# Expert outputs written back to DRAM and gathered by token, in place of a scatter by matmuls in each round

### What does this kernel compute?

```python
def moe_swiglu(x, router, w_gate, w_up, w_down):
    B, S, D = x.shape
    xt = x.reshape(-1, D)
    logits = (xt @ router).astype(jnp.float32)
    top_val, top_idx = lax.top_k(logits, TOP_K)
    gates = jax.nn.softmax(top_val, axis=-1)
    combine = jnp.sum(jax.nn.one_hot(top_idx, N_EXPERTS, dtype=jnp.float32) * gates[..., None], axis=1)
    combine = combine.astype(x.dtype)
    y = jnp.zeros_like(xt)
    for e in range(N_EXPERTS):
        y = y + combine[:, e:e + 1] * swiglu(xt, w_gate[e], w_up[e], w_down[e])
    return y.reshape(B, S, D)
...
        h = layer_norm(DEEPNORM_ALPHA * h + ff, ln_g[i, 1], ln_b[i, 1])
```

### Which lines change?

In every round but the last, the result of the round before goes from PSUM through ScalarE, times the gate, to the tile Y, and from there to the DRAM tensor by_slot, over the rows which that round has read. The tile back, Yh, Yl and the scatter's eight matmuls remain for the last round's result alone. VectorE works out four columns of indices backi: a token's slot, or, where that slot belongs to the last round (slot >= 128 (n - 1)), a row of by_slot that holds zeros. When all rounds but the last are stored, GpSimd multiplies X by ALPHA, gathers 128 rows four times by indirect DMA into Y, and adds each to X; the last layer norm's residual then adds the PSUM banks to X without ALPHA. In the last chunk of a round, one of VectorE's low parts (U_MOE + 4) comes ahead of hidden instead of behind it.

```diff
--- before.py
+++ after.py
@@ -235,6 +235,10 @@
         pick = sb("pick", [P, NT, P], F32, fm)
         ids = sb("ids", [P, 4], F32, fm)
         idi = sb("idi", [P, 4], I32, fm)
+        limit = sb("limit", [P, 1], F32, fm)
+        backs = sb("backs", [P, TOPK * NT], F32, fm)
+        backi = sb("backi", [P, TOPK * NT], I32, fm)
+        Y = sb("Y", [P, D], F32, fm)
         fm.close()
 
 
@@ -300,11 +304,12 @@
         R_dve = Stages(sem("R_dve"), ["rwl", "z", "bf", "ba", "lgT", "lg", "m1", "eq1", "ca", "i1", "oh1", "l2",
                                       "m2", "eq2", "c2", "i2", "oh2", "mask", "far", "at0", "pick0", "pick1", "df", "ov", "ovb",
                                       "ovp", "oa", "pa", "st", "ss", "os", "sl", "si", "td0", "td1", "sm", "p1", "p2",
-                                      "in", "im", "pi", "ii", "no", "nc", "ni"])
+                                      "in", "im", "pi", "ii", "no", "nc", "ni", "lm", "bm", "bx", "bi"])
         K_pe = Stages(sem("K_pe"), ["x0", "x1"])
         K_act = Stages(sem("K_act"), ["h0", "h1"])
         K_dve = Stages(sem("K_dve"), ["l0", "l1"])
         back_done, yh_done, yl_done, scattered = sem("back_done"), sem("yh_done"), sem("yl_done"), sem("scattered")
+        y_sent, y_landed, y_got, x_scaled, x_summed = (sem(n) for n in ("y_sent", "y_landed", "y_got", "x_scaled", "x_summed"))
 
 
         def cols(w, half, c0):
@@ -562,6 +567,24 @@
                       .then_inc(meta_sent, 16)
             nc.gpsimd.iota(tokens[:], pattern=[[1, SEQ]], base=1, channel_multiplier=0,
                            allow_small_or_imprecise_dtypes=True).then_inc(tokens_done, 1)
+
+
+            pool.wait_ge(sent, 16 * TOPK * NT)
+            pool.wait_ge(K_pe.sem, K_pe.after("x1", 0))
+            pool.wait_ge(R_dve.sem, R_dve.after("bi"))
+            pool.wait_ge(y_landed, ROUNDS - 1)
+            for t in range(NT):
+                nc.gpsimd.tensor_scalar(X[:, t, :], X[:, t, :], ALPHA, None, ALU.mult).then_inc(x_scaled, 1)
+            pool.wait_ge(x_scaled, NT)
+            for k in range(TOPK):
+                for t in range(NT):
+                    at = bass.IndirectOffsetOnAxis(ap=backi[:, k * NT + t:k * NT + t + 1], axis=0)
+                    if k + t:
+                        pool.wait_ge(x_summed, k * NT + t)
+                    nc.gpsimd.indirect_dma_start(out=Y[:], out_offset=None, in_=by_slot, in_offset=at)\
+                      .then_inc(y_got, 16)
+                    pool.wait_ge(y_got, 16 * (k * NT + t + 1))
+                    nc.gpsimd.tensor_tensor(X[:, t, :], X[:, t, :], Y[:], ALU.add).then_inc(x_summed, 1)
 
 
         @block.scalar
@@ -1003,11 +1026,15 @@
                     nc.scalar.activation(xeh[:, 4 * half:4 * half + 4, :].rearrange("p k s -> p (k s)"), ps[:, half, :],
                                          ACT.Copy).then_inc(K_act.sem, 1)
 
-            def output_hi(r):
-                act.wait_ge(scattered, r + 1)
+            def output(r, final=False):
                 act.wait_ge(unit_used, units(U_MOE + 5, FC * r + FC - 1))
-                nc.scalar.activation(Yh[:], ps[:, 2:4, :].rearrange("p b n -> p (b n)"), ACT.Copy,
+                nc.scalar.activation(Yh[:] if final else Y[:], ps[:, 2:4, :].rearrange("p b n -> p (b n)"), ACT.Copy,
                                      scale=meta[:, ds(r, 1), 0:1].rearrange("p a b -> p (a b)")).then_inc(yh_done, 1)
+
+            def output_sent(r):
+                output(r)
+                act.wait_ge(yh_done, r + 1)
+                act.dma_start(by_slot[ds(r * P, P), :], Y[:]).then_inc(y_sent, 16)
 
             def chunk(n, gate, turn, before_silu=None, ahead=False):
                 if not ahead:
@@ -1033,6 +1060,9 @@
 
             def round_(r, before_silu=None, ahead=False):
                 chunk(FC * r, units(U_MOE + 1, FC * r), FC * r, before_silu, ahead)
+                if before_silu:
+                    act.wait_ge(y_sent, r * 16)
+                    act.sem_inc(y_landed, 1)
                 with act.Fori(1, FC - 1) as c:
                     chunk(FC * r + c, units(U_MOE - 1, FC * r + c), FC * r + c)
                 last_chunk(FC * r + FC - 1, units(U_MOE - 1, FC * r + FC - 1), FC * r + FC - 1)
@@ -1045,16 +1075,17 @@
             act.wait_ge(meta_in, 16)
             act.wait_ge(R_dve.sem, R_dve.after("ni"))
             n = act.value_load(idi[0:1, 0:1], min_val=NE, max_val=NE + MAX_OVER)
+            with act.Fori(n, ROUNDS):
+                act.sem_inc(y_landed, 1)
             with act.Fori(1, n) as r:
-                round_(r, lambda: output_hi(r - 1))
-            output_hi(n - 1)
+                round_(r, lambda: output_sent(r - 1))
+            output(n - 1, True)
             layer_norm(3)
 
 
         @block.tensor
         def _(pe):
             pe.sem_inc(unit_used, CREDIT)
-            pe.sem_inc(scattered, 1)
             for S in (dense, moe):
                 pe.sem_inc(S["t"], 1)
 
@@ -1677,10 +1708,10 @@
                                                 stop=t == NT - 1)
                 last.then_inc(K_pe.sem, 1)
 
-            def scatter(r, final=False):
-
-                pe.wait_ge(back_done, r + 1)
-                pe.wait_ge(yl_done, r + 1)
+            def scatter():
+
+                pe.wait_ge(back_done, 1)
+                pe.wait_ge(yl_done, 1)
                 for t in range(NT):
                     for half in range(2):
                         w = slice(half * 512, half * 512 + 512)
@@ -1689,7 +1720,7 @@
                                          skip_group_check=True)
                         last = nc.tensor.matmul(o, back[:, t * P:(t + 1) * P], Yl[:, w], start=False, stop=False,
                                                 skip_group_check=True)
-                        if final and t + half < 2:
+                        if t + half < 2:
                             last.then_inc(y_last, 1)
                 last.then_inc(scattered, 1)
 
@@ -1748,8 +1779,8 @@
             pe.wait_ge(R_dve.sem, R_dve.after("ni"))
             n = pe.value_load(idi[0:1, 0:1], min_val=NE, max_val=NE + MAX_OVER)
             with pe.Fori(1, n) as r:
-                round_(r, lambda: scatter(r - 1))
-            scatter(n - 1, True)
+                round_(r, lambda: pe.wait_ge(yh_done, r))
+            scatter()
 
 
         @block.vector
@@ -1783,14 +1814,16 @@
                 def residual(t, h):
                     if t + h == 2:
                         if y_unit is None:
-                            dve.wait_ge(scattered, n + 1)
+                            dve.wait_ge(scattered, 1)
                         else:
                             dve.wait_ge(unit_used, units(y_unit))
                     elif y_unit is None:
                         dve.wait_ge(y_last, 2 * t + h + 1)
                     else:
                         dve.wait_ge(y_done, 3 * k + 2 * t + h + 1)
-                    V.scalar_tensor_tensor(out=X[:, t, columns(h)], in0=X[:, t, columns(h)], scalar=ALPHA,
+                    if y_unit is None and t + h == 0:
+                        dve.wait_ge(x_summed, TOPK * NT)
+                    V.scalar_tensor_tensor(out=X[:, t, columns(h)], in0=X[:, t, columns(h)], scalar=1.0 if y_unit is None else ALPHA,
                                            in1=ps[:, y_banks[t] + h, :], op0=ALU.mult, op1=ALU.add).then_inc(L.sem, 1)
 
                 def statistics(t, h):
@@ -2319,11 +2352,17 @@
                 step("ni", V.tensor_copy(idi[:], ids[:]))
 
 
+                step("lm", V.tensor_scalar(limit[:], ids[:, 0:1], float(P), -float(P), ALU.mult, ALU.add))
+                step("bm", V.tensor_scalar(backs[:], slots[:].rearrange("p k t -> p (k t)"), limit[:], float(P * (ROUNDS - 1)),
+                                           ALU.is_ge, ALU.mult))
+                step("bx", V.tensor_tensor(backs[:], backs[:], slots[:].rearrange("p k t -> p (k t)"), ALU.max))
+                step("bi", V.tensor_copy(backi[:], backs[:]))
+
+
             def output_lo(r):
-                dve.wait_ge(scattered, r + 1)
                 V.tensor_scalar(back[:], tokens[:], meta[:, ds(r, 1), 1:2].rearrange("p a b -> p (a b)"), None,
                                 ALU.is_equal).then_inc(back_done, 1)
-                dve.wait_ge(yh_done, r + 1)
+                dve.wait_ge(yh_done, n)
                 V.scalar_tensor_tensor(out=Yl[:], in0=ps[:, 2:4, :].rearrange("p b n -> p (b n)"),
                                        scalar=meta[:, ds(r, 1), 0:1].rearrange("p a b -> p (a b)"), in1=Yh[:].bitcast(F32),
                                        op0=ALU.mult, op1=ALU.subtract).then_inc(yl_done, 1)
@@ -2345,8 +2384,8 @@
             def last_chunk(n, up, turn):
                 lo(U_MOE + 2, turn)
                 lo(U_MOE + 3, turn)
+                lo(U_MOE + 4, turn)
                 hidden(moe, n, up, hs1, slice(1, 2))
-                lo(U_MOE + 4, turn)
                 hidden_lo(moe, n, hTh2, hTl2, slice(1, 2))
```

(2 more changed lines are left out.)

### What does the profiler show before the change?

How to read it: one execution, slowest core, us unless ns; L and a number is a source line. 1 busy time by engine, 2 the same in 40 slices (tenths; PEclk the granted TensorE clock), 3 DMA queues, 4 the chain that set the end, 5 groups by cost and what they waited for, 6 DMA issues and landing times.

```text
span 1626.3 us, 22500 instructions
## 1 busy us (share of the span) xinstructions
PE 1593.3 (98%) x8342; PEld 1347.3 (83%) x8342; DVE 1250.1 (77%) x976; ACT 1009.5 (62%) x899; POOL 111.5 (7%) x125
## 2 busy tenths in 40 slices
PE   9999999999999998999999999999999999999996
PEld 9899888888888987888888888888888888888884
DVE  6787567545447558987987987987987988988987
ACT  6645564343434554776776776766767767767763
POOL 2487000000000000300000000000000000000000
PEclk9999999999999999999999999999999999999998
DMA  8484147655545534999999999999999999999990
GB/s 292 156 282 133 53 159 245 223 175 194 195 179 190 174 129 153 373 394 386 381 378 343 383 383 334 383 387 338 383 384 332 389 381 332 387 386 329 388 389 26
DMA packets 204828, 467.61 MB, mean 288 GB/s; under 512 B 12016, under 2 KB 18416, under 8 KB 204784
## 3 DMA queue, kind: packets, MB, share of 16 engines
q1 hardware_dynamic: 201744, 460.60, 77.8%
q10 hardware_dynamic: 2336, 4.29, 0.8%
q0 software_dynamic: 704, 2.10, 0.3%
HBM read 457.51 MB, written 9.45 MB: 287 GB/s over the span
## 4 chain that ended last, share of the span: by engine, by line
PE 82%; DVE 9%; POOL 4%; issue 3%; ACT 1%; DMA 0%; DVEq 0%; SPq 0%; POOLq 0%; ACTq 0%
PE ps L1063 24%; PE ps L1065 24%; PE ps L1064 23%; DVE w_lo L1766 2%; PE ps L1488 2%; POOL X L530 2%; DVE w_lo_more L1766 2%; POOL ab L525 1%; PE ps L1097 1%; PE ps L1099 1%; PE ps L1100 1%; PE ps L1382 1%; DVE X L1812 1%; DVE X L1809 1%; DVE X L1793 1%
## 5 line engine op out<-in xcount | busy, mean ns | idle before, releaser
L1766 DVE TENSOR_TENSOR w_lo<-raw,w_hi 128x2048 fp32r<-128x2048 f32 x237 | 539.9, 2300 | 120.6 <-ACT w_hi L600 118.7
L600 ACT ACTIVATE w_hi<-raw 128x2048 fp32r<-128x2048 f32 x236 | 448.3, 1913 | 90.0 <-PE ps L1065 42.9
L1766 DVE TENSOR_TENSOR w_lo_more<-raw,w_hi_more 128x2048 fp32r<-128x2048 f32 x191 | 428.8, 2285 | 8.4 <-ACT w_hi_more L600 8.3
L600 ACT ACTIVATE w_hi_more<-raw 128x2048 fp32r<-128x2048 f32 x191 | 358.5, 1909 | 5.1 <-DMA raw<-in_moe_w_down 2.9
L888 ACT ACTIVATE hTh<-ps 128x512 fp32r<-128x512 f32 (+1 forms) x62 | 39.7, 640 | 297.5 <-PE ps L1488 297.5
L1063 PE MATMUL ps<-w_hi,xeh 128*128 128x512 f32 x480 | 187.6, 391 | 3.4 <-DVE xel L2232 2.0
L1065 PE MATMUL ps<-w_hi,xel 128*128 128x512 f32 x480 | 186.8, 389 | 0.0
L1064 PE MATMUL ps<-w_lo,xeh 128*128 128x512 f32 x480 | 186.8, 389 | 0.0
L1063 PE MATMUL ps<-w_hi_more,xeh 128*128 128x512 f32 x416 | 166.5, 400 | 0.0
L1065 PE MATMUL ps<-w_hi_more,xel 128*128 128x512 f32 x416 | 162.4, 390 | 0.0
L1064 PE MATMUL ps<-w_lo_more,xeh 128*128 128x512 f32 x416 | 162.2, 390 | 0.0
(11 more groups left out here) (349 smaller groups left out, 2768.0 us busy)
## 6 DMA issues: line engine op xcount, KB each, us to landing
raw<-in_moe_w_gate SPq DMA_DIRECT2D x112, 1024.0 KB, 7.9
raw<-in_moe_w_up SPq DMA_DIRECT2D x112, 1024.0 KB, 8.1
raw<-in_moe_w_down SPq DMA_DIRECT2D x112, 1024.0 KB, 7.2
raw<-in_gdn_w_in SPq DMA_DIRECT2D x23, 1024.0 KB, 5.9
raw<-in_ffn_w_gate SPq DMA_DIRECT2D x14, 1024.0 KB, 6.0
raw<-in_ffn_w_up SPq DMA_DIRECT2D x14, 1024.0 KB, 5.9
raw<-in_ffn_w_down SPq DMA_DIRECT2D x14, 1024.0 KB, 5.2
raw<-in_sb_w_in SPq DMA_DIRECT2D x12, 1024.0 KB, 5.4
```

Of the source, the lines that this page charges most:

```text
L600: nc.scalar.activation(unit_hi(j), raw_slot(j), ACT.Copy).then_inc(hi_done, 1)
L1766: V.tensor_tensor(unit_lo(j), raw_slot(j), unit_hi(j).bitcast(F32), ALU.subtract).then_inc(lo_done, 1)
```

### What were the times without the change?

| | |
|---|---|
| time, median of 3 runs | 1632.53 us (1628.51 to 1635.25) |
| the profiled execution's own time | 1628.11 us |
| its span | 1626.3 us |
| TensorE busy | 1593.3 us, 98% of the span |
| VectorE busy | 1250.1 us, 77% |
| ScalarE busy | 1009.5 us, 62% |
| GpSimd busy | 111.5 us, 7% |
| DMA | 467.61 MB, mean 288 GB/s |
| TensorE in the chain that ended last | 82% of the span |

### What happened to the run time?

New time over old: 0.9973, so close to no change.

| | before | changed |
|---|---|---|
| time, median of 20 runs each | 1630.88 us (1628.09 to 1635.25) | 1626.27 us (1622.2 to 1630.48) |
| ratio, 95% interval | | 0.9973 (0.9966 to 0.998) |
| the profiled execution's own time | 1628.11 us | 1626.66 us |
| its span | 1626.3 us | 1624.9 us |
| TensorE busy | 1593.3 us | 1585.7 us |

The kernel is faster by 4.6 us, 0.27%, about a third of the 12.7 us that the scatters took. 56 matmuls are gone (8342 before, 8286 after), as meant.

A forecast was written before the change was run, and what follows sets the result against it. The prediction took TensorE to bound the expert rounds: 1632.5 us minus 12.7 us of scatters plus 1 us for GpSimd gave 1620.8 us. It forecast 1620.5 us, with 8 chances in 10 between 1614 and 1631 us.

The forecast's parts named there:

- the likeliest case: Whole kernel: faster by over 0.5%, with chance 0.73; within 0.5% had 0.17, slower by over 0.5% had 0.10.
- The sum itself: Whole kernel: 1632.5 us before, minus 12.7 us for scatters, plus 1 us allowed for GpSimd, gives 1620.8 us.
- Whatever leaves TensorE's queue shortens the kernel one for one.: Eight expert rounds, about 650 to 1607 us: TensorE sets the pace, so its removed work, 12.7 us, is saved in full.
- Eight matmuls of 0.227 us: Rounds 1 to 7: the scatter of the round before goes, 1.8 us each, 12.7 us in seven.
- VectorE ... is not the bound, so I count nothing: Seven rounds: VectorE loses a 0.35 us mask and a 1.28 us remainder each time, counted as no gain.
- The stores fit into the stream: Each round's 0.5 MB store adds about 1.2% of bytes to a 382 GB/s stream and fits, barely.
- 1 us allowed for GpSimd's work: Last round: GpSimd's scale, four gathers and adds fit under its 121 us, at an allowed cost of 1 us.
- The way to slower: Seven rounds: stores, gathers and GpSimd's work make TensorE wait about 3 us each, about 1641 us; slower by over 0.5%: 0.10.

### Why was the prediction wrong?

The time, 1626.27 us, lies inside the range of 1614 to 1631 us, but the likeliest case, faster by over 0.5%, did not come: the gain is 0.27%, and 4.6 us instead of the 10.4 us from 1630.88 to the forecast 1620.5. (The sum itself set out from 1632.5 us, a median of three runs, 1.6 us above the median of twenty.)

The main cause: the eight scatter matmuls of a round had a second use. They stood between the product that VectorE turns into hs and TensorE's transposes of hs, and covered the way over VectorE. With them gone TensorE stands there in every round from 1 to 7: of the 1.81 us that a scatter took 0.87 us came back, so that a round fell from 121.12 to 120.18 us, by 0.94 us. Shown from both sides: with six matmuls of useful work put into the gap the round fell to 119.45 us and the kernel to 1621.49 us (0.9949 of before); with 0.91 us of idle matmuls put there the round stayed at 120.26 us.

Point by point:

- "Whatever leaves TensorE's queue shortens the kernel one for one." This is the step that failed. It was read from a TensorE busy 90.00 of 90.00 us. A full engine says that its work sets the pace, not that each part of it can go: what has left may have been the cover of a wait which shows no row while it is covered. The answer stood in the timeline of before: hs finished at 771.01 + 0.69 = 771.70 us, while the product it came from had started at 770.49. With the scatter's start at 770.72 replaced by the clearing, the transposes could not have begun before about 771.7 us, where one for one needed about 770.9 us. And round 0, which has no scatter, showed the wait itself before the change: its transposes of hs came at 651.03 us, 1.18 us behind the product, after 0.67 us in which TensorE stood for hs.
- Eight matmuls of 0.227 us, 1.81 us a round, 12.7 us in seven: right as the size of what was removed. 7 x 0.87 = 6.1 us of it came back as that wait.
- "VectorE ... is not the bound, so I count nothing": right for what VectorE lost. But what it gained was left out of the sum: four small operations for the gather's indices, 0.8 us, stand in round 0 ahead of an hs that TensorE waits for. That wait grew from 0.19 to 1.02 us, and TensorE's way from the first transposes of hs to the second from 17.17 to 18.02 us, by 0.85 us (read from the traces, not tested by a run). And its short operation on hs has become part of TensorE's path, by its latency and not by its load: VectorE was idle for 0.73 us ahead of it.
- The stores fit into the stream: right. The round was 120.19 us with them taken out, against 120.18 us. In the 10 us from 765 us, with a store under way, the stream moved 395 GB/s. ScalarE's waits for weights grew from 1.0 to 8.7 us, but TensorE in rounds 1 to 6 has no wait for a low part of weights, and without the stores these waits of ScalarE were 16.1 us. Why they grew stays open.
- 1 us allowed for GpSimd's work (it scales X, gathers and adds): the last round became 1.38 us longer than its neighbours (121.56 against 120.18 us). The size is nearly right by luck. The 1 us was read from a stretch, 650 to 750 us, in which TensorE was busy 99.15 of 100 us with GpSimd at work; the 0.85 us missing there are TensorE's two waits for hs, 0.67 and 0.19 us, and so the very kind of wait that the forecast overlooked. In three variants with the same arithmetic the amount was 0.9, 1.0 and 2.25 us. It is not the transfers: with the arithmetic left out and the gathers kept, the last round was 120.19 us. GpSimd's operations on X and VectorE's subtractions hold each other up: these went from 2.28 to as much as 4.50 us, and TensorE waited 0.98 us for one.
- The way to slower, transfers at their ceiling, about 3 us lost a round: did not happen. A round became shorter, and the stores' removal left it where it was.

The account: 12.7 removed - 6.1 back as the wait for hs - 1.4 from GpSimd beside VectorE - 0.85 from the index operations in round 0 = about 4.3 us by the traces, 4.6 us measured (3.3 to 5.5 us). One part of the edit has no run of its own, the low part that moved ahead of hidden in a round's last chunk. TensorE's waits in rounds 1 to 6 are those for hs, and for xel as before (1.8 us in six), so none is left that it could have caused there.

The Trainium skill, "SBUF — State Buffer", section "Who interferes with whom", states that a VectorE instruction with two SBUF inputs contends with a GpSimd instruction that reads SBUF, and calls the port pair that the two share an exclusive lock. The trace agrees: the subtraction reads raw and w_hi, both in SBUF, and rose from 2.28 us to as much as 4.50 us beside an addition that takes 2.4 us when little disturbed, nearly the sum of the two. The same section has ScalarE never waiting in that way, and here its copies of 128x2048 kept their 1.90 to 1.92 us in the same stretch.

### What carries over to other kernels?

Before taking matmuls out of a full TensorE, look at what stands on either side of them: if the one behind needs the result of the one ahead by way of another engine, measure that way (from the product's start to the start of the one that needs it, here 1.27 us) and take from it what will still stand between the two (here 0.37 us, the product's own 0.23 and the clearing's 0.14 us). The rest, 0.9 us, comes back as a wait, and only what the removed work exceeds it by is gained. Look for a place in the same trace where nothing covers the wait: round 0 had it. When such filler goes, move independent work into its place in the same edit; six matmuls did it here. Work that is moved to GpSimd as "free" should be priced by how it lengthens VectorE's operations with two inputs in SBUF; spread out it cost 1.4 us here, run end to end 7.6 us. Small operations that a change adds to an engine with no idle time ahead of a result that TensorE waits for belong into the sum: four of them, 0.8 us, cost 0.85 us here.

### What did the runs show of the hardware?

- GpSimd's 128x1024 float32 addition and VectorE's 128x2048 subtraction, run against each other without pause, took 4.3 and 4.4 us each, where alone or nearly so they take 2.4 and 2.28 us. Behind the same two multiplications, four additions end to end made the last round 7.6 us longer than its neighbours; the same four with starts 11.6 to 12.1 us apart, with gathers in between, 1.4 us.
- After TensorE had stood for 5.0 us, its granted clock was 0.51 in the following 5 us, the 1.2 GHz level, and matmuls started 0.43 us apart instead of 0.227 us; in the 66 us after that it was 1.00 again, 2.4 GHz. With a wait of 0.76 us in it, the stretch from 755 to 775 us of the changed kernel had 1.00.
- Weights moved at 391 GB/s over 90 us (780 to 870 us) without a stop of TensorE, and at 395 GB/s over 10 us (765 to 775 us) with a store of 0.5 MB under way. In the variant without GpSimd's arithmetic ScalarE waited 12.6 us for weights in the last round, and that round took 120.19 us like its neighbours.
